# Rotating the loop over output chunk pairs: a pair's branch products move behind its own gate units, its merge moves one pass later

## The chip, the cores and the metric

One core of one Trainium2 chip runs the whole kernel in one launch. The metric is the device time in microseconds (us), the median of the runs taken. TensorE is called PE, VectorE DVE, ScalarE ACT, GpSimd POOL, and SyncE SP; SP issues nearly all DMA transfers from one queue, in order.

## What is computed

A decoder block on 256 tokens of width 1024, in float32. The mixer, which the change touches, and the experts behind it:

```python
proj = jnp.einsum('bsd,dc->bsc', x, w_in)
c_b, c_c, c_x, q, k, v, g_a, g_b = jnp.split(proj, SPLITS, axis=-1)
y_conv = jnp.einsum('bsc,cd->bsd', c_b * causal_depthwise_conv(c_c * c_x, conv_w), w_out_conv)
...
y_attn = jnp.einsum('bsc,cd->bsd', o, w_out_attn)
y = jax.nn.sigmoid(g_a) * y_conv + jax.nn.sigmoid(g_b) * y_attn
return jnp.einsum('bsd,de->bse', y, w_o)
...
x = layer_norm(alpha * x + mix, ln1_g[l], ln1_b[l])
ffn = hierarchical_moe(x, w_router_group[l], w_router_expert[l], w_gate[l], w_up[l], w_down[l])
x = layer_norm(alpha * x + ffn, ln2_g[l], ln2_b[l])
```

The 32 experts (a gate, an up and a down matrix of 1 MB each) are all read, 96 MB in all; the mixer's weights are 28 MB.

## The kernel before, in words

**Units and pairs.** The mixer's weights come in 28 pairs of 1 MB. A pair is two units; a unit is 128 output columns (for `wo`, 128 rows) and is one group of products on PE. The list `sequence` gives the order: 12 pairs of the first phase (q, k, v and the convolution's three), then `lead`, then the loop over the four pairs j of output chunks (JP = 4). For a pair j there are `ga` and `gb` (the gates' two projections, 8 x 3 products with 256 columns per unit), `ca` (the two branches: convolution out and attention out, 24 products per unit) and `wo` (the merge: y times w_o, accumulated in banks 0 to 3, 12 products with 512 columns per unit). All 28 units of the first phase and the lead come before the loop; the loop's unit 0 is number U0.

**Splitting.** Each float32 operand is split in a high and a low word, and a product is three products. A weight pair is loaded into one of two `raw` buffers. Then, for each unit n, `high(n)` on ACT copies it to `wh`, slot n mod 4, and `low(n)` on DVE makes `wl` of it. `high(n)` waits until unit n - 4, which used the slot, is done (`unit_done`); PE waits for `low(n)` (`lo_done`); the load of a pair waits for the `low` of the pair two earlier.

**The loop before.** In pass j (0 to 2) PE does `ca` of pair j (function `branches`, L1202, into banks 6 and 7), `ga` and `gb` of pair j + 1 (banks 4 and 5), and `wo` of pair j (function `merge`, L1209). Behind the loop stand `ca` and `wo` of pair 3. Between `ca` and `wo` of a pair lies the y chain: ACT's sigmoid of the gates (L672), then for each half m on DVE `sig` times the branches (L871) and their sum `yt` (L874), on ACT the high word `yh` (L676), on DVE the low word `yl` (L879). The merge waits for `yl` (`yl_done`).

**Behind the mixer.** The sums get a layer norm, the router picks experts, and eight rounds of experts follow, four experts each: gather (L1293), gate and up products (L1338), down (L1370), scatter (L1379). The experts' weights lie in `gu0` and `gu1` (gate and up of four experts, 8 MB each) and `dn`. `gu1` shares its memory with the mixer's buffers: its expert 0 with `xh` and `xl`, expert 1 with `raw`, experts 2 and 3 with `wh` and `wl`. So SP loads expert 0 when the last `gb` unit is done, expert 1 when the last `low` is done (`lo_done` at UNITS, L445), and the rest when slots come free; `dn_z`, a buffer for a down matrix of the second round, takes the place of `zh` and `zl`. The gate half of `gu0` is loaded for the third round as soon as the first round has used it (L469, four loads of 512 KB, then two of 1 MB).

Of the kernel before, what the change touches and what calls it, by code (L numbers as in the profile page):

```python
# [32 lines left out]
SEQ, DM = 256, 1024  # L33
TT = SEQ // P
KC = DM // P
# [36 lines left out]
def hybrid_block(nc, x, w_in, conv_w, w_out_conv, w_out_attn, w_o, ln1_g, ln1_b,  # L72
# [18 lines left out]
    with ctx:  # L91
# [3 lines left out]
        def sem(name):  # L95
# [239 lines left out]
                   + [(n, c) for c in range(CC // 2) for n in ("cc", "cx", "cb")])  # L335
        lead = [("ga", 0), ("gb", 0)]
        NA = len(phase_a)
# [12 lines left out]
        assert U0 % NSPL == 0 and PB % NRAW == 0 and UPJ % NSPL == 0  # L350

# [14 lines left out]
        def _(sp):  # L366
# [50 lines left out]
            for n in range(PB):  # L417
                if n >= NRAW:
                    sp.wait_ge(lo_done, 2 * (n - NRAW + 1))
                load_pair(n % NRAW, *sequence[n], first=n == 0)  # L420
                if n >= 4 and n not in (7, 10):
# [3 lines left out]
            with sp.Fori(0, JP - 1) as j:  # L425
                for i, (kind, idx) in enumerate((("ca", j), ("ga", j + 1), ("gb", j + 1), ("wo", j))):
# [7 lines left out]
            for n in range(len(sequence) - 2, len(sequence)):  # L434
                sp.wait_ge(lo_done, 2 * (n - NRAW + 1))
                load_pair(n % NRAW, *sequence[n])
            load_dn_one(0, QE - 1)
# [152 lines left out]
        def _(act):  # L590
# [39 lines left out]
            for b in range(KC // 2):  # L630
                act.wait_ge(xT_ps, b + 1)
                act.activation(xh[:, 2 * b:2 * b + 2, :],
                               bank[b][:, :].rearrange("p (k s) -> p k s", k=2),
                               ACT.Copy).then_inc(xh_done, 1)
            for n in range(2):
# [10 lines left out]
            for n in range(U0):  # L646
                kind, c = unit(n)
                src = bank[4 + n % 2][:, 0:SEQ]
                if n >= UA:
# [15 lines left out]
                high(n + NSPL)  # L665
# [4 lines left out]
            def gates():  # L670
                for m in range(2):
                    act.activation(sig[:, m, :], bank[4 + m][:, :], ACT.Sigmoid).then_inc(sig_done, 1)  # L672
# [6 lines left out]
            act.wait_ge(unit_done, U0)  # L679
            gates()  # L680
            act.wait_ge(sums_zeroed, 1)
# [4 lines left out]
            with act.Fori(0, JP - 1) as j:  # L686
                for i in range(UPJ):
                    high(U0 + i + NSPL, j)
                    if i in (1, 2):
                        y_high(j, i - 1)  # L690
                    if i == 5:
                        act.wait_ge(unit_done, UPJ * j + U0 + 6)
                        gates()
            for m in range(2):
# [59 lines left out]
        def _(dve):  # L754
# [80 lines left out]
            for n in range(U0):  # L835
# [3 lines left out]
                if n == 8:  # L839
                    scale_router()  # L840
                if n >= UA:
                    attention(n - UA)
# [4 lines left out]
                if kind == "cb":  # L847
# [3 lines left out]
                    dve.engine_nop().then_inc(z_done, 1)  # L851
                low(n + NSPL)
                if kind == "cx":
# [12 lines left out]

            def y_chunk(j, m):

                dve.wait_ge(unit_done, UPJ * j + U0 + m + 1)
                dve.wait_ge(sig_done, 2 * j + m + 1)  # L870
# [18 lines left out]
            for m in range(2):  # L889
                y_chunk(JP - 1, m)  # L890
            for m in range(2):
# [187 lines left out]
        def _(pe):  # L1079
# [26 lines left out]
            def add_residual():  # L1106

                for t in range(TT):
                    for h in range(2):
                        pe.matmul(bank[2 * t + h][:, :], ident[:, :], x1n[:, t, h * HALF:(h + 1) * HALF],  # L1110
                                  start=False, stop=True, skip_group_check=True).then_inc(added, 1)

            def attention(i):
                c = i // 3
# [48 lines left out]
            for n in range(U0):  # L1163
                kind, c = unit(n)
                if n >= UA:
                    if n == UA:
                        pe.wait_ge(evac_a, UA)
                    attention(n - UA)
                if n == U0 - 1:
                    pe.wait_ge(consts, N_CONSTS)  # L1170
                    pe.wait_ge(score_sb, NH)
                    pe.wait_ge(pT_done, NH)
                    zero_sums().then_inc(sums_zeroed, 1)
                if n >= 2:
                    pe.wait_ge(lo_done, n + 1)
# [25 lines left out]

            def branches(j, m):  # L1202

                pe.wait_ge(lo_done, UPJ * j + U0 + m + 1)

                product(bank[6 + m][:, 0:SEQ], U0 + m, range(CC), zh, zl)
                product(bank[6 + m][:, SEQ:2 * SEQ], U0 + m, range(CC, KC), oh, ol).then_inc(unit_done, 1)

            def merge(j, m, at, final=False):  # L1209
# [15 lines left out]

            pe.wait_ge(ol_done, CC)
            pe.wait_ge(zl_done, CC)
            with pe.Fori(0, JP - 1) as j:
                for m in range(2):
                    branches(j, m)  # L1230
                pe.wait_ge(sig_done, 2 * j + 2)
                for i in range(2, 6):
                    pe.wait_ge(lo_done, UPJ * j + U0 + i + 1)
                    half = i // 2 - 1
# [5 lines left out]
            for m in range(2):  # L1240
                branches(JP - 1, m)
            pe.wait_ge(sig_done, 2 * JP)
            pe.wait_ge(wrb_done, 1)
            pe.matmul(bank[4][:, 0:2 * NL], ones[:, :], rsum_b[:, :], start=True, stop=True).then_inc(bias_ps, 1)
            for m in range(2):
                merge(JP - 1, m, 2, m == 1)

# [178 lines left out]
```

## Time and profile before

| what | value |
|---|---|
| median of 3 runs | 408.44 us (408.43 to 409.96) |
| the profiled execution, its own time | 408.73 us |
| its span, first to last instruction | 407.0 us |
| PE busy | 366.2 us, 90% of the span |
| DVE busy, ACT busy | 164.1 us, 137.7 us |
| DMA | 132.78 MB, mean 326 GB/s |
| chain that ended last | PE 58%, DMA 17%, SP's queue 10%, DVE 9%, ACT 3% |

PE's share is an average over two unlike parts: the mixer, up to about 190 us, and the experts behind it. Where an engine stands in the chain says what ended last there, so the chain is read in order of time, and the table above only as a whole. The two functions of DMA are to be kept apart, too: a transfer for which somebody waits, and the rate at which all transfers move.

### The profile page before, as it was taken

The numbers are of one execution on the slowest core, as the hardware profiler recorded it, in microseconds if no ns is written. First come the engines' busy times: TensorE is split into PE (matmuls) and PEld (weight loads), VectorE is DVE, ScalarE is ACT, GpSimd is POOL, SyncE is SP. The second block draws the span as 40 slices with busy tenths as digits, with TensorE's granted clock in tenths as the row PEclk, the third lists the DMA queues.
The fourth block names the chain that finished last, engine by engine and source line by source line (L and its number), as shares of the span: only waits on it lengthen the run. The fifth ranks groups of instructions, "written<-read, shape, count | busy, mean of one in ns | idle before, by whom it ended". The sixth has DMA issues, their size and how long they took to land.

```text
span 407.0 us, 8313 instructions
## 1 busy us (share of the span) xinstructions
PE 366.2 (90%) x3421; PEld 296.3 (73%) x3421; DVE 164.1 (40%) x330; ACT 137.7 (34%) x239; POOL 39.3 (10%) x45
## 2 busy tenths in 40 slices
PE   6899899999999999998899999999399498399793
PEld 6899898998999999987867676766157156157453
DVE  2555477778464646445630204121612012012026
ACT  3554463754464353434622131313013013011010
POOL 7000000000000000001000004307720000000004
PEclk9899999999999999999999999999699699699998
DMA  8699774965759587599999999999999999999952
GB/s 267 171 326 370 267 281 149 342 222 157 258 169 319 157 268 223 170 401 422 415 338 425 418 417 419 418 419 419 419 418 416 420 419 417 421 417 416 392 163 104
DMA packets 51668, 132.78 MB, mean 326 GB/s; under 512 B 2946, under 2 KB 37778, under 8 KB 40116
## 3 DMA queue, kind: packets, MB, share of 16 engines
q1 hardware_dynamic: 51332, 132.14, 85.4%
q8 instruction: 25, 0.41, 0.4%
q0 software_dynamic: 304, 0.17, 0.2%
q14 instruction: 7, 0.06, 0.0%
HBM read 131.25 MB, written 1.05 MB: 325 GB/s over the span
## 4 chain that ended last, share of the span: by engine, by line
PE 58%; DMA 17%; SPq 10%; DVE 9%; ACT 3%; issue 2%; ACTq 0%; DVEq 0%
PE bank L1094 25%; DMA gu<-in_w_up 13%; PE bank L1338 10%; SPq L389 5%; PE bank L1218 5%; PE bank L1370 5%; SPq L406 3%; PE bank L1195 3%; PE bank L1293 3%; PE bank L1379 3%; DMA dn<-in_w_down 2%; DVE wl L767 2%; DMA raw<-in_w_in 2%; PE bank L1151 2%; ACT wh L601 1%
## 5 line engine op out<-in xcount | busy, mean ns | idle before, releaser
L767 DVE TENSOR_TENSOR wl<-raw,wh 128x1024 fp32r<-128x1024 f32 x54 | 66.0, 1224 | 63.4 <-ACT wh L601 63.1
L1094 PE MATMUL bank<-xh,wh 128*128 128x256 f32 x288 | 83.4, 289 | 2.4 <-DVE wl L813 2.4
L1338 PE MATMUL bank<-gu,xg 128*32 128x256 f32 x1024 | 62.3, 404 | 23.3 <-DMA gu<-in_w_up 23.3
L1094 PE MATMUL bank<-xh,wl 128*128 128x256 f32 x288 | 82.2, 285 | 0.0
L1094 PE MATMUL bank<-xl,wh 128*128 128x256 f32 x288 | 82.1, 285 | 0.0
L601 ACT ACTIVATE wh<-raw 128x1024 fp32r<-128x1024 f32 x54 | 56.6, 1055 | 54.9 <-PE bank L1094 24.1
L1338 PEld LDWEIGHTS bank<-gu,xg 128*32 128x32 f32 x1024 | 33.6, 117 | 49.7 <-issue 28.3
L1094 PEld LDWEIGHTS bank<-xh,wh 128*128 128x128 f32 x288 | 55.9, 194 | 4.8 <-issue 4.3
L1094 PEld LDWEIGHTS bank<-xl,wh 128*128 128x128 f32 x288 | 56.0, 194 | 0.0
L1094 PEld LDWEIGHTS bank<-xh,wl 128*128 128x128 f32 x288 | 55.9, 194 | 0.0
L1293 PEld LDWEIGHTS bank<-pick,x1p 128*128 128x128 f32 x288 | 33.5, 192 | 1.2 <-issue 0.8
L1293 PE MATMUL bank<-pick,x1p 128*128 128x128 f32 x288 | 33.7, 275 | 0.7 <-DVE pick L978 0.7
L1007 DVE TENSOR_SCALAR xg<-bank,gcol,bcol 128x128 f32<-128x128 f32 x32 | 11.0, 406 | 53.6 <-PE bank L1293 53.6
L1379 PE MATMUL bank<-ys,put 128*128 128x256 f32 (+1 forms) x96 | 30.0, 460 | 0.0
L1151 PE MATMUL bank<-ident 128*128 128x128 f32 x174 | 24.6, 288 | 2.3 <-POOL ident L520 1.8
L1370 PE MATMUL bank<-dn,hT 128*32 128x256 f32 (+1 forms) x336 | 26.0, 453 | 0.6 <-DMA dn<-in_w_down 0.6
L1379 PEld LDWEIGHTS bank<-ys,put 128*128 128x128 f32 x96 | 17.5, 190 | 12.1 <-issue 10.9
L1151 PEld LDWEIGHTS bank<-ident 128*128 128x128 f32 x174 | 22.7, 203 | 3.1 <-POOL ident L520 1.8
L719 ACT ACTIVATE xg<-bank,bcol,gcol 128x128 f32<-128x128 f32 x32 | 12.0, 456 | 37.8 <-PE bank L1293 37.8
L1370 PEld LDWEIGHTS bank<-dn,hT 128*32 128x32 f32 x336 | 10.0, 109 | 14.3 <-issue 7.8
L1033 DVE TENSOR_TENSOR sg<-sg,bank 128x256 f32<-128x256 f32 x8 | 3.4, 422 | 41.9 <-ACT sg L725 41.9
L725 ACT ACTIVATE sg<-bank 128x256 f32<-128x256 f32 x8 | 3.1, 384 | 50.2 <-PE bank L1338 50.2
(207 smaller groups left out, 472.6 us busy)
## 6 DMA issues: line engine op xcount, KB each, us to landing
gu<-in_w_up SPq DMA_DIRECT2D x32, 1024.0 KB, 22.0
gu<-in_w_gate SPq DMA_DIRECT2D x30, 1024.0 KB, 17.5
dn<-in_w_down SPq DMA_DIRECT2D x24, 1024.0 KB, 18.2
raw<-in_w_in SPq DMA_DIRECT2D x40, 512.0 KB, 4.7
raw<-in_w_o SPq DMA_DIRECT2D x8, 512.0 KB, 4.9
raw<-in_w_out_conv SPq DMA_DIRECT2D x4, 512.0 KB, 3.6
raw<-in_w_out_attn SPq DMA_DIRECT2D x4, 512.0 KB, 4.6
gu<-in_w_gate SPq DMA_DIRECT2D x4, 512.0 KB, 6.2
```

Source lines behind the costliest of these rows:

```text
L389: sp.dma_start(gu[h][:, e, c, :, :], (wg_v, wu_v)[c][:, bass.ds(q * QE + e, 1), :, :]).then_inc(gu_in[h], 16)
L406: sp.dma_start(dn[:, e, :, lo:hi], wd_v[:, q * QE + e, :, lo:hi]).then_inc(dn_cols_in[i], 16)
L601: act.activation(wh[:, s, :].rearrange("p (k c) -> p k c", k=KC), raw[:, pair % NRAW, :].rearrange("p (k c) -> p k c", k=KC) [:, :, n % 2 ...
L767: dve.tensor_tensor(wl[:, s, :].rearrange("p (k c) -> p k c", k=KC), raw[:, pair % NRAW, :].rearrange("p (k c) -> p k c", k=KC) [:, :, n % ...
L1094: mm = pe.matmul(dst, w[:, k, :], v[:, i, :], start=(i == 0 and w is h and v is high_in), stop=(i == len(ks) - 1 and w is l))
L1151: pe.matmul(bank[b][:, 0:P], ident[:, :], ident[:, :], start=True, stop=True)
L1195: mm = pe.matmul(dst, v[:, k, t * P:(t + 1) * P], w[:, s:s + 2, ws], start=(k == 0 and v is xh and w is wh), stop=(k == KC - 1 and v is xl))
L1218: mm = pe.matmul(bank[2 * t + h][:, :], v[:, m, t * P:(t + 1) * P], w[:, s, h * HALF:(h + 1) * HALF], start=False, stop=True, skip_group_c ...
L1293: mm = pe.matmul(bank[4 + k // 4][:, (k % 4) * P:(k % 4 + 1) * P], x1p[:, t, k, :], pick[:, t, :, :].rearrange("p e s -> p (e s)"), start= ...
L1338: mm = pe.matmul(bank[6 - part][g, 0:DE], xg[:, k, g], w[:, e, part, k, :], start=(k == 0), stop=(k == KC - 1), skip_group_check=True)
L1370: mm = pe.matmul(bank[b][g, 0:hi - lo], hT[:, j, g], dn_of(q, e)[:, j, lo:hi], start=(j == 0), stop=(j == FC - 1))
L1379: pe.matmul(bank[2 * t + lo // HALF][:, lo % HALF:lo % HALF + hi - lo], put[:, t * P:(t + 1) * P], ys[:, lo:hi], start=False, stop=True, s ...
```

## The change

The lead takes `ca` of pair 0 too. In pass j the order is now `ga`, `gb` and `ca` of pair j + 1, then `wo` of pair j; behind the loop only `wo` of pair 3 is left. PB is 15 in place of 14 and U0 is 30 in place of 28; the number of units (56) and every product stay. The y chain of pair j + 1 is started by DVE at the end of pass j, and its two last steps (`yh`, `yl`) follow in the next pass. Since `yh` and `yl` have one buffer per half, `y_high` now waits for the merge of the pair before (`unit_done`). ACT's `gates` waits for each half's own unit and is done half by half. PE's branches wait for DVE's read of the banks (`y_link`). DVE does its `low` of a step ahead of the y chain. SP's loop is written out in full, the load of the first round's down matrices follows `gb` and not `ga`, and `dn_z` is loaded ahead of experts 2 and 3 of `gu1`. In the lead, `zero_sums` (banks 0 to 3) comes one unit of branches later relative to the gates.

```diff
-        lead = [("ga", 0), ("gb", 0)]
+        lead = [("ga", 0), ("gb", 0), ("ca", 0)]
...
-                    + [x for j in range(JP - 1) for x in (("ca", j), ("ga", j + 1), ("gb", j + 1), ("wo", j))]
-                    + [("ca", JP - 1), ("wo", JP - 1)])
+                    + [x for j in range(JP - 1) for x in (("ga", j + 1), ("gb", j + 1), ("ca", j + 1), ("wo", j))]
+                    + [("wo", JP - 1)])
...
+        AHEAD = NSPL - 2
...
             load_gu(1, 1, [0])
             sp.wait_ge(lo_done, UNITS)
             load_gu(1, 1, [1])
+            sp.wait_ge(unit_done, UNITS - 4)
+            load_dn_early(0)
             sp.wait_ge(unit_done, UNITS - 2)
             load_gu(1, 1, [2, 3], parts=[0])
-            load_dn_early(0)
...
             def y_high(j, m):
                 act.wait_ge(y_done, 2 * j + m + 1)
+                act.wait_ge(unit_done, UPJ * j + U0 + m - 1)
                 act.activation(yh[:, m, :], yt[:, m, :], ACT.Copy).then_inc(yh_done, 1)
...
                 for i in range(UPJ):
-                    high(U0 + i + NSPL, j)
-                    if i in (1, 2):
-                        y_high(j, i - 1)
-                    if i == 5:
-                        act.wait_ge(unit_done, UPJ * j + U0 + 6)
-                        gates()
+                    high(U0 + i + AHEAD, j)
+                    if i < 2:
+                        y_high(j, i)
+                    if i in (4, 5):
+                        gates(UPJ * j + U0 + 2, [i - 4])
...
+            for m in range(2):
+                y_chunk(0, m, U0 - 2)
             with dve.Fori(0, JP - 1) as j:
                 for i in range(UPJ):
+                    low(U0 + i + AHEAD, j)
                     if i < 2:
-                        y_chunk(j, i)
-                    low(U0 + i + NSPL, j)
-                    if i in (2, 3):
-                        y_low(j, i - 2)
-            for m in range(2):
-                y_chunk(JP - 1, m)
+                        y_low(j, i)
+                    if i >= 6:
+                        y_chunk(j + 1, i - 6, UPJ * j + U0 + 4)
...
             with pe.Fori(0, JP - 1) as j:
-                for m in range(2):
-                    branches(j, m)
                 pe.wait_ge(sig_done, 2 * j + 2)
-                for i in range(2, 6):
+                for i in range(4):
                     pe.wait_ge(lo_done, UPJ * j + U0 + i + 1)
...
+                for m in range(2):
+                    pe.wait_ge(y_link, 2 * j + m + 1)
+                    branches(U0 + 4 + m, j, m)
                 pe.wait_ge(seeded, 2 * TT)
                 for m in range(2):
                     merge(j, m, 6)
-            for m in range(2):
-                branches(JP - 1, m)
```

On PE, where the last merge begins, the kernel before has this; bank7 from `oh` is the second unit of pair 3's branches, L1244 a small product for the router, and L1218 the merge, which waits for `yl`:

```order
L1094 MATMUL bank7<-ol,wh 128x256
L1094 MATMUL bank7<-oh,wl 128x256
L1244 MATMUL bank4<-rsum_b,ones 128x72 [waits wrb_done,sig_done]
L1218 MATMUL bank0<-wh,yh 128x512 [waits yl_done,lo_done]
L1218 MATMUL bank0<-wl,yh 128x512
L1218 MATMUL bank0<-wh,yl 128x512
```

And the changed kernel this; L1228 is the merge, above the branch (L1236) pair 2's, which ends the last pass, and below it pair 3's:

```order
L1228 MATMUL bank3<-wh,yh 128x512
L1228 MATMUL bank3<-wl,yh 128x512
L1228 MATMUL bank3<-wh,yl 128x512
L1236 REGISTER_ALU
L1236 COMPARE_AND_BRANCH
L1251 MATMUL bank4<-rsum_b,ones 128x72 [waits wrb_done,sig_done]
L1228 MATMUL bank0<-wh,yh 128x512 [waits yl_done,lo_done]
L1228 MATMUL bank0<-wl,yh 128x512
L1228 MATMUL bank0<-wh,yl 128x512
```

Pair 3's branches have moved ahead of pair 2's merge, so that a whole merge now lies between them and the merge that needs their y.

On DVE, at the start of a pass of the loop, the kernel before begins with the y chain of the pair whose branches PE does in this pass (L871 and L874), and has each `low` (L767) behind it:

```order
L870 ISA [waits unit_done]
L871 TENSOR_TENSOR sig<-sig,bank6 128x512 [waits sig_done]
L874 TENSOR_TENSOR yt<-sig 128x256 [waits y_link]
L766 REGISTER_ALU
L767 TENSOR_TENSOR wl<-raw,wh 128x1024 [waits hi_done]
L869 REGISTER_ALU
L870 REGISTER_ALU [waits unit_done]
L871 TENSOR_TENSOR sig<-sig,bank7 128x512 [waits sig_done]
L874 TENSOR_TENSOR yt<-sig 128x256 [waits y_link]
L766 REGISTER_ALU
L767 TENSOR_TENSOR wl<-raw,wh 128x1024 [waits hi_done]
```

The changed kernel has the y chain (L876, L879) of the next pair at the end of a pass, each half behind one of the last two `low` (L771):

```order
L771 TENSOR_TENSOR wl<-raw,wh 128x1024 [waits hi_done]
L875 ISA [waits unit_done]
L876 TENSOR_TENSOR sig<-sig,bank6 128x512 [waits sig_done]
L879 TENSOR_TENSOR yt<-sig 128x256 [waits y_link]
L770 REGISTER_ALU
L771 TENSOR_TENSOR wl<-raw,wh 128x1024 [waits hi_done]
L875 REGISTER_ALU [waits unit_done]
L876 TENSOR_TENSOR sig<-sig,bank7 128x512 [waits sig_done]
L879 TENSOR_TENSOR yt<-sig 128x256 [waits y_link]
L889 REGISTER_ALU
L889 COMPARE_AND_BRANCH
```

The last `low` of a pass, in the last pass that of unit 55, now stands behind the first half of the y chain, where before no y chain stood among the last four.

## Rows read from the trace of the kernel before

**Rows 1.** The page's 40 slices of the span: DMA busy tenths, GB/s moved.

```profile
DMA  8699774965759587599999999999999999999952
GB/s 267 171 326 370 267 281 149 342 222 157 258 169 319 157 268 223 170 401 422 415 338 425 418 417 419 418 419 419 419 418 416 420 419 417 421 417 416 392 163 104
```

**Rows 2.** Chain that ended last, in order of time: start, us, what.

```profile
171.44 5.47 PE bank L1218 x24
176.91 5.77 PE bank L1094 x48
182.70 0.70 DVE sig L871
183.42 0.43 DVE yt L874
183.85 0.34 DVE yl L879
184.33 5.74 PE bank L1218 x24
264.42 26.55 DMA gu<-in_w_up
381.52 9.10 DMA dn<-in_w_down
```

**Rows 3.** Waits of PE: waiter, releaser: us, times, longest.

```profile
PE bank L1338 <- DMA gu<-in_w_up: 23.3, 4, 8.2
PE bank L1218 <- DVE yl L879: 1.5, 1, 1.5
```

**Rows 4.** Busy us by stretch: PE, PEld, DVE, ACT, POOL; PEclk, DMA share, GB/s.

```profile
105.40:182.70 77.30, 77.30 (x580) 74.36 (x578) 41.08 (x46) 36.57 (x46) 0.00 (x0) 1.00 0.72 241
182.70:184.33 1.63, 0.14 (x3) 0.03 (x1) 1.45 (x3) 0.42 (x1) 0.00 (x0) 1.00 1.04 432
```

**Rows 5.** The same columns, for three stretches of the transfers.

```profile
176.00:206.00 30.00, 27.39 (x234) 24.38 (x236) 18.76 (x69) 14.42 (x20) 1.13 (x2) 1.00 1.01 417
206.00:213.00 7.00, 7.00 (x108) 4.76 (x102) 1.31 (x4) 1.98 (x4) 0.00 (x0) 1.00 0.93 309
213.00:388.00 175.00, 151.21 (x1686) 98.77 (x1678) 32.82 (x84) 33.12 (x69) 26.25 (x11) 0.94 1.01 416
```

**Rows 6.** Timeline of ACT, DVE, PE, 175 to 185 us; idle before, releaser, in brackets.

```profile
175.76 2.25 ACT L601 ACTIVATE wh<-raw 128x1024 fp32r<-128x1024 f32 x2 [2.25 <-DMA raw<-in_w_o]
176.86 2.41 DVE L767 TENSOR_TENSOR wl<-raw,wh 128x1024 fp32r<-128x1024 f32 x2 [3.06 <-ACT wh L601]
179.82 0.69 DVE L871 TENSOR_TENSOR sig<-sig,bank 128x512 f32<-128x512 f32 x1 [0.56 <-PE bank L1094]
182.50 0.34 PE L1244 MATMUL bank<-rsum_b,ones 128*128 128x72 f32 x2
184.33 0.47 PE L1218 MATMUL bank<-wh,yh 128*128 128x512 f32 x1 [1.49 <-DVE yl L879]
```

**Rows 7.** Waits of ACT, 105 to 183 us: waiter, releaser: us, times, longest.

```profile
ACT wh L601 <- DMA raw<-in_w_in: 6.1, 2, 3.1
```

**Rows 8.** Timeline of SP's queue.

```profile
168.06 1.59 SPq L381 DMA_DIRECT2D raw<-in_w_o  x2
171.86 0.80 SPq L389 DMA_DIRECT2D gu<-in_w_up  x1
179.29 0.33 SPq L389 DMA_DIRECT2D gu<-in_w_gate  x1
190.09 0.81 SPq L389 DMA_DIRECT2D gu<-in_w_up  x2
205.42 2.60 SPq L469 DMA_DIRECT2D gu<-in_w_gate  x4
```

**Rows 9.** Landing of the gu load issued at 171.86 us.

```profile
DMA to landing us min/median/max: 11.3/11.3/11.3
```

**Rows 10.** Landing of raw loads (512 KB each) issued from 160 to 180 us.

```profile
DMA to landing us min/median/max: 3.5/4.5/6.6
```

More of the change, by code:

```diff
@@ L348, in hybrid_block @@
         UPJ = 8
+        AHEAD = NSPL - 2
         UA = 12
-        assert U0 % NSPL == 0 and PB % NRAW == 0 and UPJ % NSPL == 0
+        assert UPJ % NSPL == 0 and UNITS == U0 + UPJ * (JP - 1) + 2
         def unit(n):
@@ L420, in _ @@
                 load_pair(n % NRAW, *sequence[n], first=n == 0)
-                if n >= 4 and n not in (7, 10):
+                if n >= 4 and n not in (7, 10, 14):
                     e, c = ahead.pop(0)
@@ L424, in _ @@
             assert not ahead
-            with sp.Fori(0, JP - 1) as j:
-                for i, (kind, idx) in enumerate((("ca", j), ("ga", j + 1), ("gb", j + 1), ("wo", j))):
+            for j in range(JP - 1):
+                for i, (kind, idx) in enumerate((("ga", j + 1), ("gb", j + 1), ("ca", j + 1), ("wo", j))):
                     sp.wait_ge(lo_done, UPJ * j + 2 * (PB + i - NRAW + 1))
@@ L433, in _ @@
                         load_dn_one(0, j)
-            for n in range(len(sequence) - 2, len(sequence)):
-                sp.wait_ge(lo_done, 2 * (n - NRAW + 1))
-                load_pair(n % NRAW, *sequence[n])
+            n = len(sequence) - 1
+            sp.wait_ge(lo_done, 2 * (n - NRAW + 1))
+            load_pair(n % NRAW, *sequence[n])
             load_dn_one(0, QE - 1)
@@ L634, in _, with gates @@
                                ACT.Copy).then_inc(xh_done, 1)
+            def gates(done, halves=range(2)):
+                for m in halves:
+                    act.wait_ge(unit_done, done + m + 1)
+                    act.activation(sig[:, m, :], bank[4 + m][:, :], ACT.Sigmoid).then_inc(sig_done, 1)
             for n in range(2):
@@ L648, in _ @@
                 src = bank[4 + n % 2][:, 0:SEQ]
-                if n >= UA:
+                if UA <= n < U0 - 2:
                     attention(n - UA)
@@ L664, in _ @@
                     act.activation(cc_t[:, c % 2, :], src, ACT.Copy).then_inc(evac_a, 1)
-                high(n + NSPL)
+                if n + NSPL < U0 + AHEAD:
+                    high(n + NSPL)
+                if n == U0 - 3:
+                    gates(U0 - 4)
                 if kind == "cb":
@@ L668, in _ @@
                     act.activation(zh[:, c, :], z_t[:, :], ACT.Copy).then_inc(zh_done, 1)
-            def gates():
-                for m in range(2):
-                    act.activation(sig[:, m, :], bank[4 + m][:, :], ACT.Sigmoid).then_inc(sig_done, 1)
             def y_high(j, m):
                 act.wait_ge(y_done, 2 * j + m + 1)
+                act.wait_ge(unit_done, UPJ * j + U0 + m - 1)
                 act.activation(yh[:, m, :], yt[:, m, :], ACT.Copy).then_inc(yh_done, 1)
-            act.wait_ge(unit_done, U0)
-            gates()
             act.wait_ge(sums_zeroed, 1)
@@ L687, in _ @@
                 for i in range(UPJ):
-                    high(U0 + i + NSPL, j)
-                    if i in (1, 2):
-                        y_high(j, i - 1)
-                    if i == 5:
-                        act.wait_ge(unit_done, UPJ * j + U0 + 6)
-                        gates()
+                    high(U0 + i + AHEAD, j)
[3 more added lines that the diff above has]
+                        gates(UPJ * j + U0 + 2, [i - 4])
             for m in range(2):
@@ L840, in _ @@
                     scale_router()
-                if n >= UA:
+                if UA <= n < U0 - 2:
                     attention(n - UA)
@@ L851, in _ @@
                     dve.engine_nop().then_inc(z_done, 1)
-                low(n + NSPL)
+                if n + NSPL < U0 + AHEAD:
+                    low(n + NSPL)
                 if kind == "cx":
@@ L865, in _, with y_chunk @@
                     dve.wait_ge(zl_done, c + 1)
-            def y_chunk(j, m):
-                dve.wait_ge(unit_done, UPJ * j + U0 + m + 1)
+            def y_chunk(j, m, done):
+                dve.wait_ge(unit_done, done + m + 1)
                 dve.wait_ge(sig_done, 2 * j + m + 1)
@@ L1111, in add_residual, with branches @@
                                   start=False, stop=True, skip_group_check=True).then_inc(added, 1)
+            def branches(n, j, m):
+                pe.wait_ge(lo_done, UPJ * j + n + 1)
+                if m == 0:
+                    pe.wait_ge(ol_done, CC)
+                    pe.wait_ge(zl_done, CC)
+                product(bank[6 + m][:, 0:SEQ], n, range(CC), zh, zl)
+                product(bank[6 + m][:, SEQ:2 * SEQ], n, range(CC, KC), oh, ol).then_inc(unit_done, 1)
             def attention(i):
@@ L1164, in _ @@
                 kind, c = unit(n)
-                if n >= UA:
+                if UA <= n < U0 - 2:
                     if n == UA:
@@ L1173, in _ @@
                     zero_sums().then_inc(sums_zeroed, 1)
+                if kind == "ca":
+                    branches(n, 0, c % 2)
+                    continue
                 if n >= 2:
@@ L1200, in _ @@
                 mm.then_inc(unit_done, 1)
[L1202 to L1207, printed above, removed]
             def merge(j, m, at, final=False):
@@ L1224, in merge @@
                     mm.then_inc(unit_done, 1)
-            pe.wait_ge(ol_done, CC)
-            pe.wait_ge(zl_done, CC)
             with pe.Fori(0, JP - 1) as j:
-                for m in range(2):
-                    branches(j, m)
                 pe.wait_ge(sig_done, 2 * j + 2)
-                for i in range(2, 6):
+                for i in range(4):
                     pe.wait_ge(lo_done, UPJ * j + U0 + i + 1)
-                    half = i // 2 - 1
+                    half = i // 2
                     product(bank[4 + i % 2][:, half * SEQ:(half + 1) * SEQ], U0 + i, range(KC),
                             xh, xl).then_inc(unit_done, 1)
+                for m in range(2):
+                    pe.wait_ge(y_link, 2 * j + m + 1)
+                    branches(U0 + 4 + m, j, m)
                 pe.wait_ge(seeded, 2 * TT)
@@ L1239, in _ @@
                     merge(j, m, 6)
-            for m in range(2):
-                branches(JP - 1, m)
             pe.wait_ge(sig_done, 2 * JP)
@@ L1245, in _ @@
             for m in range(2):
-                merge(JP - 1, m, 2, m == 1)
+                merge(JP - 1, m, 0, m == 1)
             def transpose_tile(t):
```

## The prediction, written before the changed kernel was run

> **What bounds the kernel now.** I read the page's slices first, because they split the span in two. Up to about 173 us the transfers move between 149 and 370 GB/s a slice; behind it they stay near 418, slice 20 (338) apart, almost to the end [rows 1]. The chain of waits, in order of time, says the same from the other side: through the mixer it is PE, and from 264 us on it holds waits for expert weights, 26.55 us of one load and in the end 9.10 of the last down matrices [rows 2]. PE's own list of waits agrees: 23.3 us for `gu`, and one wait of 1.5 us for `yl` [rows 3]. So there are two stages with two limits. In the mixer's loop PE is busy 77.30 of 77.30 us [rows 4]: nothing that ACT, DVE or the loads do there ends anything, and only less PE time or fewer PE gaps count. Behind it the transfers are the limit, and a PE that is earlier gains only where it lets bytes move that would not have moved.
>
> Where, then, do the transfers have time to give? Three stretches answer it: 417 GB/s from 176 to 206 us, 309 from 206 to 213, 416 from 213 to 388 [rows 5]. The dip costs 7 x (417 - 309) / 417 = 1.8 us of transfer time, and it is the only hole in 212 us. It begins where SP issues the four half loads of the third round, at 205.42 us, when PE's first round releases them [rows 8].
>
> **The change, step by step.**
>
> *PE's end of the mixer.* Before, the last branches run from 176.91 to 182.68, and the merge begins at 184.33, because DVE's chain of 0.70, 0.43 and 0.34 us lies between [rows 2]. Afterwards pair 2's merge, 5.47 us [rows 2], stands there instead. The small product (two passes, 182.50 and 0.12 later) ran inside the gap; it is now on the path, and the merge can begin some 0.12 us after its second pass, at about 182.75 [rows 6]. So the gap is worth 184.33 - 182.75 = 1.6 us. The last merge took 5.74 instead of 5.47 us [rows 2], which may go too: 1.9 at most. The bound from below is 0, if y were late all the same. But pair 3's `yt` is ready in the middle of pair 2's merge, and `yh` and `yl` of half m need only the half m of that merge to be done, half a merge (2.7 us) ahead of their use; the two copies take under 1 us (0.34 for `yl`). What is late next is nothing on PE until the norm.
>
> *Inside the loop* I put the change at 0. No product is added, and 100% busy cannot become shorter. It could become longer, if one of the moved waits came late. Each unit's split may begin when the unit four earlier is done; ACT needs 2.25/2 and DVE 2.41/2 us for it [rows 6], 2.3 together, and three units of at least 2.7 lie between: 8.2 - 2.3 = 5.9 us in hand. The longest wait of ACT for a raw buffer, 3.1 us [rows 7], fits in it; behind such a wait queue `y_high` and `gates`, which have even more. The new wait of `y_high` is for a merge unit whose slot the `high` in front of it has already waited for; the new wait of DVE's y chain is for the branch unit that the `low` in front of it depends on. PE's wait for `y_link` asks for a read made a pass earlier. The lead holds the same units; `zero_sums` moves behind one of them, and the seeds that wait for it have four units of cover.
>
> *From the merge to the first round of experts* everything hangs on the merge by PE, ACT and DVE alone, so all of it comes 1.6 us earlier, the half loads at 205.42 [rows 8] too.
>
> *The transfers.* The same bytes move. Their saturated stretch begins with the last `wo` load (168.06) and the first `gu1` loads, which follow when the last `gb` ends, at 171.44 (the second is issued at 171.86) [rows 2, 8]. By then the same units have run in either order, so this start does not move. From there to 206 there is no hole to fill: what is issued earlier only queues longer (`dn_z`, the loads at 190.09). So of PE's 1.6 us only what fills the dip comes out at the end. Bounds: 1.6, if the dip is a queue that ran thin and being 1.6 us earlier mends it; 0, if the half loads are slow by themselves. The row between is the DMA share: 0.93 in the dip, 1.01 beside it [rows 5]. So the transfer engines stood idle for 0.08 x 7 = 0.56 us, and for the remaining 1.2 they were busy with slower packets. Idle time is what an earlier issue can fill; the slow packets I take as they are. I take 0.56.
>
> The Trainium skill speaks on either side here, in "DMA: Bandwidth & Descriptors", section "Rules for kernel authors". It advises at least 1 MiB per DMA for full bandwidth; by that the half loads would be slow wherever they stand, and the gain would be 0. It also says that issuing a transfer early overlaps its fixed setup cost; by that the dip would close and the gain would be 1.6. The trace can't tell them apart, as every half load in this stage stands in the dip.
>
> *One transfer becomes later.* `low` of the last unit, which frees `raw` for expert 1 of `gu1`, now stands behind the first half of a y chain on DVE. Before, both last `low` end at 176.86 + 2.41 = 179.27, and the load is issued at 179.29 [rows 6, 8]. Afterwards 0.69 + 0.43 us [rows 2, 6] lie between the two, and it is issued at about 180.4. Cover: the load ahead of it, issued at 171.86, took 11.3 us and landed at 183.2 [rows 8, 9]. A transfer of 512 KB on an idle queue landed in 3.5 us [rows 10], of which 1.25 is transfer at 417 GB/s, so the issue must lead by 2.3 us; 180.4 + 2.3 = 182.7 is still ahead of 183.2. So 0; with the cover gone it costs at most the 1.1 us of the delay.
>
> *The rest at nothing:* SP's written-out loop (SP waits for DVE at each of these loads), the down load one pair later (its first use lies in the first round of experts, behind the mixer), the gates in halves (same two instructions).
>
> **Sum.** The profiled execution took 408.73 us, 407.0 of span and 1.7 around it. Minus 0.56 gives 408.2. Its own time lies 0.3 above the median of the three runs, 408.44; from that the sum gives 407.9 us. A measurement of this kernel tells about 0.5%, 2.0 us, from no change, so this forecast reads as "no change" with a small gain in it.
>
> **Rivals.**
>
> *A. The dip closes: 1.6 us or a little more, 406.8 us.* For it: the dip begins within a microsecond of the issue of the half loads, which wait for PE. Against it: the engines were 93% busy.
>
> *B. Nothing comes out: 408.4 us.* The half loads are slow by their size, or the transfers' time is fixed from 168 us on. For it: 417 before and 416 after the dip [rows 5], so all the rest of the path is the same bytes at the same rate. Against it: the idle 8%.
>
> *C. A hole opens at 182 us: 409.5 us at most.* The late `gu1` load (180.4) finds the queue empty; the margin worked out above is only 0.5 us. It decides as soon as issue to first byte takes more than 2.8 us. Then up to 1.1 us of transfer time is lost, of which an earlier first round gives nothing back. This ends slower than before, though inside what can be told apart.
>
> *D. The loop stalls: 411 us or more.* If a split came later than the 5.9 us in hand, PE would wait in each of three passes; from 1 us a pass on, 3 us, this outweighs everything, since the `gu1` loads then start 3 us later. For it: the moved ACT and DVE steps stand in one queue with the splits. Against it: DVE is busy 41.08 and ACT 36.57 of 77.30 us [rows 4], half their time.
>
> *E. The change doesn't do what it says:* PE still waits for `yl` ahead of the last merge, because `y_high` waits for pair 2's merge. Then the time is B's.
>
> **How the numbers follow.** Chances: forecast (407.5 to 408.2) 0.42, A 0.20, B and E 0.22, C 0.08, D 0.05, and 0.03 for a gain above A's. The likeliest gives 407.9. Its neighbours A and B with 0.84 in all lie from 406.7 to 408.5; C's bound with a tenth of the chance lifts the upper end to 409.2, and the 0.3 between one execution and the median widens the lower to 406.6. Faster by over 0.5% would be under 406.4: A's upper part and what lies above, 0.08. Slower by over 0.5% is over 410.5: D, 0.05, and a little of C, together 0.06. The remaining 0.86 is the same.
>
> **What would show it.** Right: PE's list of waits has no `yl` any more; the last merge begins near 182.7 and the half loads are issued near 203.8; the stretch from there for 7 us moves more than 309 GB/s, with a share near 1.0; the saturated stretch still begins at 171.4 with the first `gu1` load. Wrong: if the half loads' stretch moves 309 as before (then B), if GB/s drop between 181 and 184 (then C), or if PE shows any wait between 105 and 183 us (then D). If the half loads come 1.6 us earlier, the transfers run at 417 throughout, and the end is not earlier, then something behind 213 us, which I took as fixed, is wrong.

## The result and the profile after

The changed kernel took 406.20 us (median of 20 runs, 404.33 to 408.91), the kernel before beside it 408.89 (20 runs, 407.82 to 411.34). The ratio is 0.9932, with a 95% interval from 0.9917 to 0.9946: 0.7% faster, 2.7 us. That is more than the 0.5% that can be told from no change, and below the predicted range. The profiled execution shown here took 407.38 us with a span of 405.6; it is one of the longer ones of its kernel.

The page's slices of the changed kernel (DMA busy tenths, GB/s), which answer to [rows 1]: the slice that moved 338 before moves 395 now.

```profile
DMA  8869874965747768699999999999999999999942
GB/s 270 236 233 384 284 283 147 337 231 160 262 154 232 256 183 309 190 387 424 415 395 420 418 419 418 414 418 418 420 416 412 423 418 418 419 418 418 386 143 104
```

Its chain that ended last (start, us, what), beside [rows 2], has the last merge right behind pair 2's merge, with no step of DVE between. From 262 us on it hangs on expert weights as before.

```profile
177.06 5.47 PE bank L1228 x24
182.71 5.50 PE bank L1228 x24
188.22 1.85 PE bank L1259 x16
...
262.73 27.20 DMA gu<-in_w_up
...
379.82 9.44 DMA dn<-in_w_down
```

In its list of PE's waits (waiter, releaser: us, times, longest) the 1.5 us for `yl` of [rows 3] is gone, and the sum for `gu` is nearly unchanged, 23.2 after 23.3:

```profile
PE bank L1345 <- DMA gu<-in_w_up: 23.2, 4, 8.2
PE bank L1165 <- POOL ident L522: 1.8, 1, 1.8
PE bank L1099 <- DVE wl L817: 1.5, 1, 1.5
```

The timeline of DVE (start, us, line, operation; idle before in brackets), for [rows 6]: the last `low` (178.20) stands behind the first half of a y chain, as the new order has it. The two last `yl` are made from 180.40 and from 183.08 us.

```profile
177.17 0.43 DVE L879 TENSOR_TENSOR yt<-sig 128x256 f32<-128x256 f32 x1
178.20 1.22 DVE L771 TENSOR_TENSOR wl<-raw,wh 128x1024 fp32r<-128x1024 f32 x1 [0.60 <-ACT wh L603]
...
180.40 0.42 DVE L884 TENSOR_TENSOR yl<-yt,yh 128x256 fp32r<-128x256 f32 x1
183.08 0.42 DVE L884 TENSOR_TENSOR yl<-yt,yh 128x256 fp32r<-128x256 f32 x1 [2.27 <-ACT yh L683]
```

PE's timeline at the same place has the small product (two passes) and, behind it, the first product of the last merge at 182.51 us. The second `yl`, done at 183.50, is used only in the second half of that merge, 2.7 us on.

```profile
182.37 0.34 PE L1251 MATMUL bank<-rsum_b,ones 128*128 128x72 f32 x2
182.51 0.48 PE L1228 MATMUL bank<-wh,yh 128*128 128x512 f32 x1
```

SP's queue, for [rows 8]: the half loads are issued at 203.59 us instead of 205.42, expert 1 of `gu1` at 179.45 instead of 179.29. The first `gu1` load is issued at 171.33 instead of 171.47. [rows 8] don't have this row of the kernel before; it stands first here, and behind it are those of the changed kernel. (The prediction took 171.44, where the merge begins in [rows 2].)

```profile
171.47 0.34 SPq L389 DMA_DIRECT2D gu<-in_w_gate  x1
...
171.33 0.34 SPq L390 DMA_DIRECT2D gu<-in_w_gate  x1
...
179.45 0.33 SPq L390 DMA_DIRECT2D gu<-in_w_gate  x1
...
180.68 0.33 SPq L442 DMA_DIRECT2D dn_z<-in_w_down  x1
...
203.59 2.53 SPq L471 DMA_DIRECT2D gu<-in_w_gate  x4
```

And the stretches of the transfers (columns as in [rows 4], last the share and GB/s), for [rows 5]: the 7 us behind the half loads move 378 GB/s at a share of 1.00. [rows 5] have 309 for a window that begins 0.6 us behind the issue; from the issue on it was 317 before. There is also a new, smaller hole at 180 to 184 us.

```profile
176.00:203.60 27.60, 26.47 (x206) 23.02 (x209) 17.93 (x69) 13.15 (x18) 1.13 (x2) 1.00 1.00 411
203.60:210.60 7.00, 7.00 (x113) 4.77 (x106) 1.33 (x5) 2.30 (x4) 0.00 (x0) 1.00 1.00 378
203.60:215.60 12.00, 12.00 (x165) 7.04 (x158) 1.75 (x6) 3.41 (x6) 0.00 (x0) 1.00 1.01 398
215.60:388.00 172.40, 149.03 (x1653) 97.63 (x1651) 30.80 (x83) 32.14 (x67) 26.19 (x11) 0.93 1.01 415
180.00:184.00 4.00, 4.00 (x21) 3.32 (x20) 1.35 (x5) 0.74 (x2) 0.00 (x0) 1.00 0.93 348
```

PE's side came out as planned. So the question is how 1.8 us of PE became 2.7 us at the end, where the prediction let 0.56 through.

### The profile page after: what moved, and what is told of

Its sections match the earlier page's. It is cut to its first block, busy times and chain, and to the rows that moved or that the text cites. A ratio compares the mean times of both kernels' runs of the same rounds, so it can differ in the third digit from the quotient of the medians.

```text
span 405.6 us, 8255 instructions
## 1 busy us (share of the span) xinstructions
PE 366.4 (90%) x3421; PEld 296.2 (73%) x3421; DVE 162.1 (40%) x330; ACT 137.5 (34%) x239; POOL 39.3 (10%) x45
## 4 chain that ended last, share of the span: by engine, by line
PE 58%; DMA 17%; SPq 10%; DVE 9%; ACT 3%; issue 2%; POOL 0%; DVEq 0%; ACTq 0%; POOLq 0%
PE bank L1099 23%; DMA gu<-in_w_up 13%; PE bank L1345 10%; PE bank L1228 5%; SPq L390 5%; PE bank L1377 5%; SPq L407 3%; PE bank L1165 3%; PE bank L1212 3%; PE bank L1300 3%; PE bank L1386 3%; DMA dn<-in_w_down 2%; DVE wl L771 2%; DMA raw<-in_w_in 2%; ACT wh L603 1%
## 5 line engine op out<-in xcount | busy, mean ns | idle before, releaser
L771 DVE TENSOR_TENSOR wl<-raw,wh 128x1024 fp32r<-128x1024 f32 x54 | 66.0, 1224 | 62.0 <-ACT wh L603 61.8
L1099 PE MATMUL bank<-xh,wh 128*128 128x256 f32 x288 | 82.5, 286 | 2.4 <-DVE wl L817 1.5
L1345 PE MATMUL bank<-gu,xg 128*32 128x256 f32 x1024 | 62.9, 407 | 23.2 <-DMA gu<-in_w_up 23.2
L1345 PEld LDWEIGHTS bank<-gu,xg 128*32 128x32 f32 x1024 | 33.9, 117 | 49.9 <-issue 28.5
```

Source lines behind the costliest of these rows:

```text
L771: dve.tensor_tensor(wl[:, s, :].rearrange("p (k c) -> p k c", k=KC), raw[:, pair % NRAW, :].rearrange("p (k c) -> p k c", k=KC) [:, :, n % ...
L1099: mm = pe.matmul(dst, w[:, k, :], v[:, i, :], start=(i == 0 and w is h and v is high_in), stop=(i == len(ks) - 1 and w is l))
L1345: mm = pe.matmul(bank[6 - part][g, 0:DE], xg[:, k, g], w[:, e, part, k, :], start=(k == 0), stop=(k == KC - 1), skip_group_check=True)
```

## The experiments

Two marks are used: G, the issue of the first `gu1` load (where the full stretch of transfers begins), and H, the issue of the first half load; E is the end of the span. Theory Q: in the kernel before, the transfers have used up nearly all that had been issued by the time H comes, so E hangs on H, and H on the last merge. Its rivals: the bytes behind 168 us are fixed and only idle time fills (the prediction's step); the gain is from SP's part of the change; the half loads are slow by their size; it differs by chance between executions.

**Copies.** Each kernel was run once more unchanged, so there is no diff.

> The kernel before, unchanged, against itself: how far two sets of runs of one kernel lie apart, and whether a second profile shows the same two places of slow transfers (from 171 to 174 us, and the 7 us behind the half loads). All theories: ratio 1.000, within 0.3%. Theory 1 (the dip belongs to the order of events): the stretch behind the half loads again moves near 309 GB/s. Theory 2 (such dips come by chance, at other places in other executions): it moves over 370 GB/s here, or the slow stretch at 171 us is gone.

> The changed kernel again, unchanged, for a second profile. All theories: ratio 0.993, within 0.3%. From the first gu1 load to the end of the span it took 234.3 us in its first profile, and 235.5 to 236.9 in three profiles with the merge of the kernel before; if the gap of 1.8 us comes out one to one, it is again 234 to 235 here.

Measured: 0.9992 [0.9974, 1.001] and 0.9931 [0.9905, 0.9957]. The windows of the 12 us behind H: first the kernel before, then its copy, then the copy of the changed kernel, with the 4 us that begin 8 us behind G.

```profile
205.40:217.40 12.00, 12.00 (x165) 7.04 (x158) 1.80 (x6) 3.41 (x6) 0.00 (x0) 1.00 0.97 359
```

```profile
204.40:216.40 12.00, 12.00 (x165) 7.04 (x158) 1.78 (x6) 3.42 (x6) 0.00 (x0) 1.00 0.97 345
```

```profile
201.50:213.50 12.00, 12.00 (x165) 7.03 (x158) 1.80 (x6) 3.41 (x6) 0.00 (x0) 1.00 1.02 406
177.29:181.29 4.00, 4.00 (x21) 3.33 (x20) 1.70 (x5) 0.84 (x2) 0.00 (x0) 1.00 0.98 397
```

The gain and the dip's filling are the kernel's, not one execution's. The copy's time from G to E, 233.3 us, lies below the 234 to 235 that were expected. The hole at 180 us is not one execution's, but its depth differs. These 4 us moved 352 GB/s in the first execution (179.33 to 183.33) and 397 in the copy, whose marks all stand 2 us earlier. They moved 342 to 375 in four more executions of the new order (the pads and the shorter merge, below), and 385 to 424 in the five of the order before. The last expectation below has no hole in the copy; it rests on a window that lies 2 us too late there.

**SP's part alone:** in the kernel before, the loop of loads is written out and the down load comes one pair of raw loads later, as in the change.

```diff
-            with sp.Fori(0, JP - 1) as j:
+            for j in range(JP - 1):
...
-                    if i == 1:
+                    if i == 2:
```

> The kernel before with only SP's part of the change: its loop written out in full, and the load of the first round's down matrices one pair later. Theory 1 (the gain is PE's): ratio 1.000. Theory 2 (the loads around the end of the loop): ratio 0.994 to 0.997, and the stretch from 170 to 176 us moves about 360 GB/s where the kernel before moved 278.

Measured: 1.0004 [0.9985, 1.0024], H - G = 33.9 us as before. To within about 1 us, the gain is not from SP. The window of the 12 us behind H has the lowest rate of all here, at a share of 1.00:

```profile
205.40:217.40 12.00, 12.00 (x165) 7.04 (x158) 1.77 (x6) 3.42 (x6) 0.00 (x0) 1.00 1.00 343
```

**PE's gap put back as work.** In the changed kernel, idle products stand ahead of the last merge: 16, then 8, then 4 calls (the first number in the line). A call is two passes of 0.11 us each (32 instructions for the 16 calls), so the pads last 3.62, 1.83 and 0.94 us; the first was meant to last about half as long.

```diff
+            stay_warm(16, 5)
             for m in range(2):
                 merge(JP - 1, m, 0, m == 1)
```

> The changed kernel with 16 idle products of 128 columns on PE ahead of the last merge, which delay it by about 1.8 us, the wait that the change removed; all else as changed. Theory 1 (the gain is PE's 1.8 us, which lets the first round release the half loads earlier): nearly all the gain goes, ratio to the kernel before 0.998 to 1.000. Theory 2 (the gain lies in the transfers around the end of the loop, whose saturated stretch starts earlier): most of it stays, ratio 0.994 to 0.996. If both have a part, in between.

> The changed kernel with 8 idle products ahead of the last merge. The 16 of the run before took 3.56 us and not 1.8, so 8 take 1.78 us and put the last merge where it begins in the kernel before (184.3 us). Theory 1 (all of the change's gain is the 1.8 us of PE): the time of the kernel before, ratio 0.998 to 1.002. Theory 2 (part of it lies elsewhere in the rotation, in the loads or the loop): 0.996 to 0.998, the rest of the gain staying.

> The changed kernel with 4 idle products ahead of the last merge, 0.9 us, half of the removed wait. If the gain is a matter of the queue's depth when the half loads come, about 1 us in the changed kernel, half the delay costs under half of the gain: ratio to the kernel before 0.993 to 0.996. If every 0.1 us of PE counts alike: 0.9965 to 0.998.

Measured: 1.0079 [1.005, 1.0107], 1.002 [0.9997, 1.0042] and 0.9976 [0.9957, 0.9995]. The chains of the three: pad, then last merge (in the third also 18 idle products of the router).

```profile
181.05 3.62 PE bank L1165 x32
184.67 5.46 PE bank L1228 x24
```

```profile
182.73 1.83 PE bank L1165 x16
184.56 5.46 PE bank L1228 x24
```

```profile
182.44 0.94 PE bank L1165 x8
183.38 5.46 PE bank L1228 x24
...
195.52 3.17 PE bank L1165 x18
```

With 8 calls the last merge begins 0.23 us later than before [rows 2], H comes 0.1 us later behind G, and the whole gain is gone, although order, loop and loads are the change's. So the gain is PE's time ahead of the last merge; a part from elsewhere, as the second theory had it (0.996 to 0.998), did not show. The loss grows with each pad: against the change's 0.9932 the pads cost 0.44, 0.88 and 1.47% of 408.9, which is 1.8, 3.6 and 6.0 us for 0.94, 1.83 and 3.62 us of PE. The threshold that was expected of the small pad, under half of the gain lost, isn't there: about two thirds went. In the profiled execution of the small pad H came another microsecond late for a reason of its own (the last section), so its trace is left out of the table below; E - G was 236.5 us there, as in the kernels without a gain, though its median lies between.

**The merge made shorter instead.** The last merge leaves out its products with the low word of y (8 of 24); once in the kernel before, once in the changed one, where the condition is `at == 0`.

```diff
-                        for v, w in ((yh, wh), (yh, wl), (yl, wh)):
+                        for v, w in ((yh, wh), (yh, wl), (yl, wh))[:2 if at == 2 else 3]:
```

> The kernel before with the low word of y left out of the last merge: 8 products of 512 columns less, 1.8 us of PE, behind the same wait of 1.5 us. No part of the rotation is in it. Theory 1: the same gain as the change, ratio 0.992 to 0.995, and a stretch behind the half loads that moves over 370 GB/s. Theory 2: less than two thirds of it, ratio 0.996 or more.

> The changed kernel with the low word of y left out of the last merge, 1.8 us less of PE on top of the change. Theory 1, as long as the queue still runs thin when the half loads come: another 1.8 to 2.7 us, ratio to the kernel before 0.986 to 0.989. Theory 3 (with the change the queue is thick enough, and from here on the bytes set the end): 0.5 us or less, ratio 0.991 to 0.993.

Measured: 0.9941 [0.9919, 0.9962] and 0.9933 [0.9908, 0.9959]. The windows of the 12 us behind H, first from the kernel before, then from the changed one:

```profile
203.50:215.50 12.00, 12.00 (x165) 7.04 (x158) 1.79 (x6) 3.41 (x6) 0.00 (x0) 1.00 1.02 410
```

```profile
200.90:212.90 12.00, 12.00 (x165) 7.04 (x158) 1.77 (x6) 3.42 (x6) 0.00 (x0) 1.00 1.02 413
```

Without any rotation, 1.8 us of PE (H - G falls from 34.0 to 32.2) bring the change's gain; another 1.7 us on top of the change bring nothing. And the same four 512 KB loads, whose 12 us moved at 343 to 359 GB/s, move at 410 where they come earlier: they are not slow by their size alone.

**Whole loads.** The four half loads and the two behind them become four whole ones, issued when the second gate half is free; once for each kernel.

```diff
-            for i in range(2):
-                ks = slice(i * KHALF, (i + 1) * KHALF)
-                sp.wait_ge(gate_ps[i], over)
-                for e in range(QE // 2):
-                    sp.dma_start(gu0[:, e, 0, ks, :], wg_v[:, 2 * QE + e, ks, :]).then_inc(gate2_in, 16)
-            for e in range(QE // 2, QE):
+            sp.wait_ge(gate_ps[1], over)
+            for e in range(QE):
                 sp.dma_start(gu0[:, e, 0, :, :], wg_v[:, 2 * QE + e, :, :]).then_inc(gate2_in, 16)
...
-                            pe.wait_ge(gate2_in, 16 * (QE + QE // 2))
+                            pe.wait_ge(gate2_in, 16 * QE)
```

> The kernel before with the four half loads (512 KB) of the third round's gate weights made two whole ones (1 MB), issued at the second release, about 1.7 us after the first. Theory S (the loads are slow because they are small, once the queue ahead of them is empty): what the dip cost falls away and the wait for the release grows, about even, ratio 0.997 to 1.001, and behind the issue the stretch moves over 400 GB/s. Theory T (an empty queue costs its time whatever the size of the loads): slower by up to the 1.7 us, ratio 1.002 to 1.006.

> The same edit in the changed kernel, where the half loads find the queue about 1 us deep. Theory S: even, ratio to the kernel before 0.992 to 0.995. Theory T: the queue runs empty for about 0.7 us, and some of the gain is lost, ratio 0.994 to 0.997.

Measured: 1.0004 [0.9986, 1.0023] and 0.9943 [0.9916, 0.997]. The windows of the 2 us behind the issue and of 12, before with whole loads, then after with them:

```profile
206.60:208.60 2.00, 2.00 (x44) 1.20 (x40) 0.42 (x1) 0.38 (x1) 0.00 (x0) 1.00 0.46 86
206.60:218.60 12.00, 12.00 (x139) 7.12 (x132) 1.74 (x5) 2.13 (x5) 0.00 (x0) 1.00 0.92 365
```

```profile
204.60:206.60 2.00, 2.00 (x44) 1.23 (x40) 0.42 (x1) 0.38 (x1) 0.00 (x0) 1.00 0.83 250
204.60:216.60 12.00, 12.00 (x139) 7.15 (x132) 1.73 (x5) 2.13 (x5) 0.00 (x0) 1.00 0.98 391
```

Loads of twice the size turn the dip into a short, deep hole and change the time of neither kernel. They were issued 2.8 and 1.7 us later behind G than H in the kernels that they were made from (about 1 us of the 2.8 is a fall of the clock, last section), and no loss shows. For the kernel before that is theory S of the expectations, and theory T, by which the later issue costs time (1.002 to 1.006), missed; for the changed kernel 0.9943 lies in both ranges. So with the queue nearly empty the size seems to count after all: behind the hole the whole loads of the kernel before moved 421 GB/s for 10 us (from its two lines), where its half loads had 359 over 12 us. This also shows the emptied queue plainly: 86 GB/s at a share of 0.46 for 2 us.

**The hole at 180 us.** Two orders of SP's loads in the changed kernel: `dn_z` ahead of expert 1 of `gu1`, and, in the second, half of that load early as well.

```diff
+            sp.wait_ge(unit_done, UNITS - 4)
+            load_dn_early(0)
             sp.wait_ge(lo_done, UNITS)
             load_gu(1, 1, [1])
-            sp.wait_ge(unit_done, UNITS - 4)
-            load_dn_early(0)
```

```diff
-            sp.wait_ge(lo_done, UNITS)
-            load_gu(1, 1, [1])
+            sp.wait_ge(lo_done, UNITS - 2)
+            load_gu(1, 1, [1], parts=[0])
             sp.wait_ge(unit_done, UNITS - 4)
             load_dn_early(0)
+            sp.wait_ge(lo_done, UNITS)
+            load_gu(1, 1, [1], parts=[1])
```

> The changed kernel with the load of dn_z ahead of the wait for the last low, so that it is issued at about 177.2 us in place of 180.7. If the weak stretch of the changed kernel from 180 to 184 us (348 GB/s) is a queue that ran empty, it moves over 410 GB/s here and the time falls by 0.5 to 0.7 us against the changed kernel, ratio to the kernel before about 0.9915. If that stretch has another cause, or what comes later makes up for it, the ratio stays at 0.993.

> The changed kernel with the gate half of gu1's expert 1 loaded when the first raw buffer is free (about 173.7 us, before 179.4), then dn_z at 177.2, and the up half as before: the queue has work all the way from 169 us to the half loads. With the change the bytes set the end, so only holes count: the hole near 180 us (0.5 us in one profile of the changed kernel, none in the other) closes, and the half loads find a queue 0.5 us deeper. Expected 0.2 to 0.6 us against the changed kernel, ratio to the kernel before 0.991 to 0.9935; over 0.995 if loads ahead of the last raw buffers hold something up.

Measured: 0.9924 [0.9898, 0.9951] and 0.9947 [0.9927, 0.9968]; neither can be told from the change. The first was to save 0.5 to 0.7 us, the second 0.2 to 0.6; in the second, nothing of it shows, and the ratio lies above the range that was expected. The window from 180 to 184 us of the first, and the 12 us behind H of the second:

```profile
180.00:184.00 4.00, 4.00 (x20) 3.36 (x19) 1.24 (x4) 0.60 (x2) 0.00 (x0) 1.00 1.02 424
```

```profile
202.70:214.70 12.00, 12.00 (x165) 7.04 (x158) 1.75 (x6) 3.41 (x6) 0.00 (x0) 1.00 0.98 375
```

The hole closes in the first, and in the second too (418 GB/s in the 4 us that begin 8 us behind G). No gain shows; half a microsecond would be within the intervals. In the second kernel the bytes moved earlier are missing behind H: 375 instead of 398 to 406.

**The account of bytes.** For each profiled execution the GB/s of windows of at most 4 us, times their lengths, were added up from a mark to the end: the MB still to be moved. From H on SP issues four loads of 512 KB, 66 of 1 MB, 4 MB in smaller pieces and 1 MB of output, 73 MB in all (73 x 1.0486 = 76.5 in the table's units of 10^6 bytes). In the same stretch the pages' DMA rows have 0.28 MB of instructions and 0.03 of other small transfers, which makes 76.85; what the column "at H" has above that was issued and not yet moved. The two kernels with whole loads are not in the table, since their H is another event: there E came 199.7 and 199.8 us behind the issue, 201.1 to 203.0 in the first ten rows.

| kernel | H - G, us | left at G + 28 | at H | at G + 36 | at G + 45 | E - G, us | timed ratio |
|---|---|---|---|---|---|---|---|
| before | 33.95 | 80.03 | 77.57 | 76.79 | 73.66 | 235.53 | 1 |
| copy of before | 33.94 | 80.03 | 77.53 | 76.78 | 73.75 | 236.23 | 0.9992 |
| SP's part | 33.93 | 79.71 | 77.45 | 76.80 | 73.71 | 236.93 | 1.0004 |
| pad of 1.83 us | 34.04 | 79.80 | 77.54 | 76.81 | 73.72 | 236.35 | 1.002 |
| pad of 3.62 us | 35.82 | 80.03 | 77.32 | 77.26 | 74.22 | 238.03 | 1.0079 |
| before, shorter merge | 32.20 | 79.79 | 78.03 | 76.53 | 72.76 | 233.78 | 0.9941 |
| after | 32.26 | 79.75 | 77.94 | 76.55 | 72.87 | 234.27 | 0.9932 |
| copy of after | 32.25 | 79.73 | 77.91 | 76.47 | 72.75 | 233.31 | 0.9931 |
| `dn_z` first | 32.25 | 79.60 | 77.86 | 76.45 | 72.73 | 234.41 | 0.9924 |
| half a load early | 32.25 | 79.49 | 77.71 | 76.27 | 72.89 | 233.87 | 0.9947 |
| after, shorter merge | 30.53 | 79.99 | 78.91 | 76.70 | 72.94 | 235.13 | 0.9933 |

Read it by columns. At G + 28 the kernels differ by up to 0.5 MB, in no order that the times follow. Two microseconds behind H (G + 36) the four kernels with H at 34 us stand at 76.78 to 76.81, whatever they had moved earlier. That is, to within 0.1 MB, what is issued from H on (76.85): all that was issued before is used up, and only what H and the issues behind it bring can go on. At G + 45 there are, besides the long pad, two groups, 73.66 to 73.75 and 72.73 to 72.94: 0.9 MB apart, which is 2.1 us at 416 GB/s, and E - G shows 2.3: 236.3 against 233.9 in the mean of the four and of the five kernels (H - G near 34.0 and near 32.2). The last row has 1.0 MB more in the queue at H than the change, and nothing more at G + 45: from there on the bytes set the end.

No run moves H alone with its loads as they are. The pads and the shorter merge move all that waits for PE's first round of experts, H being the first of it; the whole loads come later, but have another size.

## Why the prediction was wrong

*PE's end of the mixer:* right. The gap is gone, and the last merge began at 182.51 instead of 184.33 us, 1.8 where 1.6 was forecast and 1.9 was the bound.

*Inside the loop:* right. No wait of PE came up, and G stood at 171.33 us (171.47 before). Rival D didn't occur.

*The half loads* came at 203.59 us, 203.8 forecast: right.

*SP's part at nothing:* right to within about 1 us, the interval of its run alone.

*The later `gu1` load:* rival C's hole did open in the profiled execution, 4 x (416 - 348) / 416 = 0.65 us of transfer time, although the load was issued at 179.45 and not at 180.4. In the copy it was shallower (397), and closing it gave nothing measurable. "0" held as far as the runs can tell, but not by the cover that was named, which did not keep the transfers going. In the table the bytes that were moved or missed early leave no trace at G + 45.

***The transfers:* this is the step that failed**, and of it the sentence that of PE's 1.6 us only the idle 0.56 us comes out, the slow packets being taken "as they are". They were not a property of the loads. The same four loads at the same size moved 343 to 359 GB/s over 12 us where 0.6 to 0.7 MB was left in the queue at H (77.45 to 77.57, less 76.85), 375 where it was 0.9, and 398 to 410 where it was 1.0 to 1.2. Why the packets are slower with less in the queue, no run shows. The share of 0.93 in the dip was no measure of what an earlier issue could fill: SP's part alone had 343 GB/s at a share of 1.00. Of what the Trainium skill says in "DMA: Bandwidth & Descriptors", section "Rules for kernel authors", the runs agree with the advice to issue early (1.7 us earlier, the same loads moved at 398 to 410 GB/s). They don't show 1 MiB as the limit by itself: whole loads changed neither kernel's time.

*The size of the ceiling* failed too. Rival A had the mechanism, at 1.6 us or a little more, and the end lay beyond it (406.2 against its 406.8). I had taken the dip's 1.8 us as all that could be lost, from one execution. That execution had lost time earlier as well, without a cost that one could see: the table has it at 80.03 at G + 28, two others of its group at 79.71 and 79.80, and all of them equal at G + 36. The loss that H could give back is the 0.9 MB, 2.1 us. About 1.7 of it is H itself coming earlier, the rest the fuller rate behind it.

*What stays open:* the profiles give 2.1 to 2.3 us, the medians 2.7, and the pads cost 1.7 to 2.0 us of median for each us of PE, where E - G of the two larger ones rose by 2.4 and 4.1 us for 1.83 and 3.62. One execution of each kernel, whose E - G differ by up to 1.4 us within a group, is too few to say whether this factor is real. The fall of the clock in the profiled small pad (last section), about 1 us, may have a part in it; how many of the timed runs had one is not known.

## What to carry to other kernels

A stretch at full DMA rate is not proof that the bytes set the end. Look for the issue that waits for a compute engine, and add up what is issued and not yet moved when it comes: if that is a microsecond or two of transfer (here 0.7 MB, 1.7 us), the end hangs on the engine that releases it, and bytes moved earlier are used up and gain nothing. Here 1.8 us of the engine counted in full, and with 0.4 MB more in the queue a further 1.7 us brought nothing. A dip's cost should be taken as bytes left at a mark behind it, over several executions, and not from the DMA share inside it.

## What the runs showed of the hardware

The transfer rate hung on how much was outstanding, at a share that hardly told it: 343 to 359 GB/s at shares of 0.97 to 1.00 against 398 to 413 at 1.00 to 1.02, for the same loads over 12 us. Why is not shown.

In two of the 14 profiled executions (the pad of 0.94 us, and the kernel before with whole loads) the granted clock of TensorE fell from 1.00 to 0.50, from 2.4 to 1.2 GHz, in the router's stage; ahead of it PE had done its small products of 36 columns and begun the idle ones that fill its wait for DVE. The windows of the first (columns as above, PEclk third from the end):

```profile
193.00:194.00 1.00, 1.00 (x11) 1.00 (x11) 0.00 (x0) 1.00 (x2) 0.00 (x0) 1.00 1.12 459
...
194.50:197.00 2.50, 2.50 (x11) 2.13 (x10) 2.22 (x16) 2.48 (x2) 0.00 (x0) 0.50 1.01 410
```

There the 18 idle products have 3.17 us of the chain (shown with the pads); by the timeline they took 3.37 us, and 2.17 in the kernel before. So H - G was 34.21 us, where the change's 32.25 and the pad's 0.94 make 33.2. H hangs on this stage, so such an execution loses about 1 us ahead of it. How often it happens was not tried.
